# Spreading gain rows and weight row sums over the partitions: matmuls with ones, or a store and a broadcast load

### What is the reference?

```python
def rms_norm(x, g):
    return x * lax.rsqrt(jnp.mean(x * x, axis=-1, keepdims=True) + EPS) * g

def gmlp_mixer(h, w_in, b_in, ln_g, ln_b, w_s, b_s, w_out):
    u, v = jnp.split(jax.nn.gelu(h @ w_in + b_in), 2, axis=-1)
    v = layer_norm(v, ln_g, ln_b)                       # 16 groups of 128 features
    ws = w_s * jnp.tril(...)[None]                      # 16 x 128 x 128
    v = jnp.einsum('gts,bnsgc->bntgc', ws, v) + b_s.T[:, :, None]
    return (u * v) @ w_out

for layer in range(2):
    sh_m, sc_m, g_m, sh_f, sc_f, g_f = split(c_act @ ada_w[layer] + ada_b[layer], 6)
    y = mixer(modulate(rms_norm(x, pre_mix_g[layer]), sh_m, sc_m))
    x = x + g_m * rms_norm(y, post_mix_g[layer])
    y = swiglu(modulate(rms_norm(x, pre_ffn_g[layer]), sh_f, sc_f))
    x = x + g_f * rms_norm(y, post_ffn_g[layer])
```

### What does the change do?

The matmuls with ones are gone, with the diagonals and copies around them. The gain columns are stored from `bcol` to a row in device memory (1024 numbers, one 4-byte element at a time), and a second transfer loads this row into all 128 partitions. The row sums are reduced by VectorE from the untransposed weights, stored in the same way (2048 numbers) and loaded as a row of 8 KB into all partitions. SyncE issues these ten transfers between its weight loads, and waits there for the column and for the store. TensorE no longer waits for `gain_ready`; VectorE waits for the loads in `first_products` and `token_bias`.

```diff
@@ buffers
+        gain_d = nc.dram_tensor("gain_d", (4, D), F32, kind="Internal").ap()
+        row_d = nc.dram_tensor("row_d", (1, GW), F32, kind="Internal").ap()
+        row_sum = place("row_sum", [P, 16])
+        row_b = place("row_b", [P, 16, P], at=ph + 16 * K)
@@ SyncE
+            def gain_store(n):
+                sp.wait_ge(gain_col, n + 1)
+                with nc.allow_non_contiguous_dma(reason="a column per feature chunk"):
+                    sp.dma_start(gain_d[n].rearrange("(k p) -> p k", p=P), bcol[:]).then_inc(gain_moved, 16)
+
+            def gain_load(n):
+                sp.wait_ge(gain_moved, 32 * n + 16)
+                sp.dma_start(gain_row[:], gain_d[n:n + 1, :].broadcast_to([P, D])).then_inc(gain_moved, 16)
+
+            def rows_beside_v(i, j):
+                if (i, j) == (1, 1):
+                    sp.wait_ge(row_ready, 1)
+                    with nc.allow_non_contiguous_dma(reason="a column per group"):
+                        sp.dma_start(row_d[0].rearrange("(g t) -> t g", t=P), row_sum[:]).then_inc(row_moved, 16)
+                if (i, j) == (2, 0):
+                    sp.wait_ge(row_moved, 16)
+                    sp.dma_start(row_b[:].rearrange("p g t -> p (g t)"), row_d.broadcast_to([P, GW])).then_inc(row_moved, 16)
+                if (i, j) == (3, 1):
+                    gain_store(0)
-            load_stage(sp, "mlp_v", skip=2, unroll=True)
-            load_stage(sp, "mlp_u", unroll=True)
-            def load_out(name, slots):
+            load_stage(sp, "mlp_v", rows_beside_v, skip=2, unroll=True)
+            load_stage(sp, "mlp_u", lambda i, j: gain_load(0) if (i, j) == (0, 0) else None, unroll=True)
+            def load_out(name, slots, gain=None):
                 st = S[name]
                 for g in range(2):
                     for x in range(len(st.units[g])):
                         load_unit(sp, st, src_of[name], 0, g, x)
+                        if gain and (g, x) == (0, 4):
+                            gain_store(gain)
+                        if gain and (g, x) == (0, 6):
+                            gain_load(gain)
...
-            load_out("down0", {(0, 4 + n): 42 + n for n in range(6)})
+            load_out("down0", {(0, 4 + n): 42 + n for n in range(6)}, gain=1)
             load_stage(sp, "k")
+            gain_store(2)
...
-            for name in ("v", "q"):
-                load_stage(sp, name)
+            load_stage(sp, "v")
+            gain_load(2)
+            load_stage(sp, "q")
...
-            load_stage(sp, "down1")
+            load_out("down1", {}, gain=3)
@@ TensorE
-                pe.wait_ge(gain_ready, n + 1)
...
-            def spread_gain(n):
-
-                pe.wait_ge(bdiag_ready, n + 1)
-                for half in range(2):
-                    ins = pe.matmul(GAIN_BANKS[n][half], ones[:], gain_row[:, half * T:(half + 1) * T], start=True, stop=True)
-                ins.then_inc(gain_ps, 1)
...
-            def row_sums(q):
-                pe.matmul(R_BANKS[q], ones[:], ws_t[:, 4 * q:4 * q + 4, :].rearrange("p g t -> p (g t)"), start=True, stop=True).then_inc(r_ps, 1)
...
-                if (i, j, k) == (1, 1, 4):
-                    pe.wait_ge(wst_ready, 4)
-                    for q in range(3):
-                        row_sums(q)
-                if (i, j, k) == (2, 1, 4):
-                    pe.wait_ge(r_read, 1)
-                    row_sums(3)
-                if (i, j, k) == (3, 1, 4):
-                    pe.wait_ge(r_read, 4)
-                    spread_gain(0)
...
-                if (g, k) == (0, 4):
-                    spread_gain(1)
...
-                if (i, j, k) == (0, 1, 0):
-                    spread_gain(2)
...
-                if (g, k) == (0, 4):
-                    spread_gain(3)
@@ VectorE
-            def gain_diagonal(gain, gate_col):
-
-                dve.tensor_tensor(bcol[:], gate_col, gain, ALU.mult)
-                dve.drain()
-                dve.tensor_tensor(gain_row[:].rearrange("p (k n) -> p k n", k=DC), ident[:].unsqueeze(1).broadcast_to([P, DC, P]),
-                                  bcol[:].unsqueeze(2).broadcast_to([P, DC, P]), ALU.mult).then_inc(bdiag_ready, 1)
-
-            def gain_copy(n):
-                dve.wait_ge(gain_ps, n + 1)
-                dve.tensor_copy(gain_row[:, 0:T], GAIN_BANKS[n][0])
-                dve.tensor_copy(gain_row[:, T:D], GAIN_BANKS[n][1]).then_inc(gain_ready, 1)
-                dve.drain()
+            def gain_columns(gain, gate_col):
+
+                dve.tensor_tensor(bcol[:], gate_col, gain, ALU.mult).then_inc(gain_col, 1)
...
             def first_products(n):
 
+                dve.wait_ge(gain_moved, 32 * (n + 1))
...
             def token_bias(q):
-                dve.wait_ge(r_ps, q + 1)
-                src = (aux[:, 0, :], aux[:, 1, :], ms[:], aux[:, 0, :])[q]
+                dve.wait_ge(row_moved, 32)
                 for n in range(4):
                     g = 4 * q + n
-                    ins = dve.scalar_tensor_tensor(q_bias[:, g, :], src[:, n * P:(n + 1) * P], par_c[:, 50 + g:51 + g],
-                                                   q_bias[:, g, :], ALU.mult, ALU.add)
-                ins.then_inc(r_read, 1)
+                    dve.scalar_tensor_tensor(q_bias[:, g, :], row_b[:, g, :], par_c[:, 50 + g:51 + g],
+                                             q_bias[:, g, :], ALU.mult, ALU.add)
...
                 if (i, j) == (0, 1):
                     for q in range(4):
                         weights_copies(q)
+                    dve.tensor_reduce(row_sum[:], ws_raw[:], mybir.AxisListType.X, ALU.add).then_inc(row_ready, 1)
...
-            gain_diagonal(par_b[:, 48:56], mod[:, 40:48])
-            gain_copy(1)
+            gain_columns(par_b[:, 48:56], mod[:, 40:48])
```

More of the change, by code:

```diff
@@ L317, in build_program @@
             "sg_ready", "a_hi", "act_ready", "ws_masked", "wst_ps", "wst_ready"))
[L318 to L321, removed]
+        v_added, v_gelu, ln_moments, ln_std, v_norm = (sem(n) for n in (
+            "v_added", "v_gelu", "ln_moments", "ln_std", "v_norm"))
+        row_ready, row_moved, gain_col, gain_moved = (sem(n) for n in (
+            "row_ready", "row_moved", "gain_col", "gain_moved"))
+        mix_ps, mix_read, hsq_ready, hs_ps, hstd = (sem(n) for n in (
+            "mix_ps", "mix_read", "hsq_ready", "hs_ps", "hstd"))
         kq_ready, sw_zero, sw_split_hi, sw_split, f_ps, f_read = (sem(n) for n in (
@@ L337, in build_program @@
         out_act, last_inv = sem("out_act"), sem("last_inv")
-        mix_t, p_t, bdiag_ready, gain_ps, out_ready, hm_std, hm_scaled, diag_ready, ada_first_ps, v_norm_act, ln_ready, gain_ready = (sem(n) for n in (
-            "mix_t", "p_t", "bdiag_ready", "gain_ps", "out_ready", "hm_std", "hm_scaled", "diag_ready", "ada_first_ps", "v_norm_act", "ln_ready", "gain_ready"))
+        mix_t, p_t, out_ready, hm_std, hm_scaled, diag_ready, ada_first_ps, v_norm_act, ln_ready = (sem(n) for n in (
+            "mix_t", "p_t", "out_ready", "hm_std", "hm_scaled", "diag_ready", "ada_first_ps", "v_norm_act", "ln_ready"))
         S_PARTS = [[(0, 0), (0, 1), (1, 0), (1, 1)], [(2, 1), (2, 0), (3, 1), (3, 0)]]
@@ L509, in build_program @@
         OUT_BANKS = [[bank(0), bank(1), bank(2), bank(3)], [aux[:, 0, :], aux[:, 1, :], ms[:], ada_ps[:]]]
-        GAIN_BANKS = [(aux[:, 0, :], aux[:, 1, :])] * 2 + [(ms[:], ada_ps[:]), (aux[:, 0, :], aux[:, 1, :])]
         XB_BANKS = [(bank(0), aux[:, 0, :]), (bank(1), aux[:, 1, :]), (aux[:, 0, :], aux[:, 1, :]), (ms[:], ada_ps[:])]
@@ L1776, in wide_turned @@
                 pe.wait_ge(ada_ready, q + 1)
+                if (q, half) == (0, 0):
+                    pe.wait_ge(wst_ready, 4)
                 if q or half:
@@ L1860, in _ @@
             WS_BANKS = [aux[:, 0, :], aux[:, 1, :], ms[:], ada_ps[:]]
-            R_BANKS = [aux[:, 0, :], aux[:, 1, :], ms[:], aux[:, 0, :]]
-            def row_sums(q):
-                pe.matmul(R_BANKS[q], ones[:], ws_t[:, 4 * q:4 * q + 4, :].rearrange("p g t -> p (g t)"), start=True, stop=True).then_inc(r_ps, 1)
             def token_weights(i, j, k):
@@ L1891, in mix_tokens @@
                 if g == 0:
-                    pe.wait_ge(gain_ready, 1)
+                    pe.wait_ge(wst_ready, 4)
                 if g >= 2:
@@ L1945, in squares_behind @@
                 return after
-            def fox_gain(i, j, k):
-                if (i, j, k) == (0, 1, 0):
-                    spread_gain(2)
-            gemm("k", hh, hl, h_ready, CH["hkv"], squares_behind(0), unroll=True, before_chunk=fox_gain, n=1)
+            gemm("k", hh, hl, h_ready, CH["hkv"], squares_behind(0), unroll=True, n=1)
             def forget_gates(i, j):
@@ L1967, in fox_ahead @@
                 if (i, j, k) == (1, 1, 2):
-                    pe.wait_ge(gain_ready, 3)
                     first_scores(pe, fx)
@@ L1984, in _ @@
             gemm("gu1", hh, hl, h_ready, CH["h3"], n=2)
-            def last_gain(g, k):
```

(14 more changed lines are left out.)

### What does the profiler show before the change?

One profiled execution on the slowest core, in us unless ns is written; L12 is line 12 of the kernel. 1 busy time (PEld: TensorE's weight loads), 2 busy tenths in 40 slices (PEclk: granted clock), 3 DMA queues, 4 the chain that ended last, 5 costly groups with the idle time before them and its releaser, 6 DMA issues. The chain is left out here.

```text
span 1933.0 us, 27045 instructions
## 1 busy us (share of the span) xinstructions
PE 1894.0 (98%) x10410; PEld 1589.7 (82%) x10410; DVE 783.2 (41%) x1390; ACT 733.7 (38%) x1201; POOL 958.5 (50%) x550
## 2 busy tenths in 40 slices
PE   7999999999999999999999999999999999999998
PEld 4998888888888878988578888888786988776998
DVE  5666543543344235544735010110227770127213
ACT  4324324422222255455846222222344323347335
POOL 1435653555545435575634555554443443547652
PEclk9999999999999999999999999999999999999999
DMA  9555543656656323225513333323232334321232
GB/s 350 161 169 162 174 156 96 185 179 198 189 175 213 126 86 89 77 88 150 157 54 88 98 98 98 97 88 98 85 82 76 91 102 97 91 75 39 66 103 95
DMA packets 223718, 236.98 MB, mean 123 GB/s; under 512 B 16288, under 2 KB 184008, under 8 KB 223352
## 3 DMA queue, kind: packets, MB, share of 16 engines
q1 hardware_dynamic: 218784, 219.57, 37.6%
q10 hardware_dynamic: 4824, 15.88, 2.5%
HBM read 232.63 MB, written 2.79 MB: 122 GB/s over the span
## 5 line engine op out<-in xcount | busy, mean ns | idle before, releaser
L859 POOL TENSOR_TENSOR w_lo<-raw,w_hi 128x1024 fp32r<-128x1024 f32 (+1 forms) x296 | 718.4, 2441 | 498.8 <-ACT w_hi L852 483.3
L1594 PE MATMUL acc<-hh,w_hi 128*128 128x512 f32 (+1 forms) x1472 | 552.7, 375 | 6.4 <-POOL w_lo L859 3.7
L1594 PE MATMUL acc<-hh,w_lo 128*128 128x512 f32 (+1 forms) x1472 | 546.0, 371 | 0.0
L1594 PE MATMUL acc<-hl,w_hi 128*128 128x512 f32 (+1 forms) x1472 | 545.8, 371 | 0.0
L852 ACT ACTIVATE w_hi<-raw 128x1024 fp32r<-128x1024 f32 (+1 forms) x292 | 304.4, 1052 | 406.9 <-DMA raw<-in_ffn_w_down 158.1
L1594 PEld LDWEIGHTS acc<-hh,w_hi 128*128 128x128 f32 x1472 | 277.3, 188 | 63.6 <-issue 14.8
L1594 PEld LDWEIGHTS acc<-hh,w_lo 128*128 128x128 f32 x1472 | 277.3, 188 | 48.0
L1594 PEld LDWEIGHTS acc<-hl,w_hi 128*128 128x128 f32 x1472 | 277.5, 189 | 46.1 <-issue 0.2
L2186 DVE SCALAR_TENSOR_TENSOR ada_wide<-ada_raw,c_act,ada_wide 128x1024 f32<-128x1024 f32 x84 | 153.8, 1832 | 148.3 <-DMA ada_raw<-in_ada_w 117.8
L1594 PE MATMUL acc<-w_hi,hh 128*128 128x256 f32 x672 | 191.8, 285 | 0.0
L1594 PE MATMUL acc<-w_hi,hl 128*128 128x256 f32 x672 | 190.2, 283 | 0.0
(11 more groups left out here) (561 smaller groups left out, 2840.3 us busy)
## 6 DMA issues: line engine op xcount, KB each, us to landing
raw<-in_ffn_w_gu SPq DMA_DIRECT2D x176, 256.0 KB, 3.2
raw<-in_w_in SPq DMA_DIRECT2D x52, 512.0 KB, 3.6
ada_raw<-in_ada_w SPq DMA_DIRECT2D x50, 512.0 KB, 6.2
raw<-in_ffn_w_down SPq DMA_DIRECT2D x44, 512.0 KB, 3.6
raw<-in_a_w_in SPq DMA_DIRECT2D x32, 512.0 KB, 3.8
ada_raw<-in_ada_w ACTq DMA_DIRECT2D x30, 512.0 KB, 5.7
raw<-in_a_w_out SPq DMA_DIRECT2D x16, 512.0 KB, 3.6
ada_raw<-in_kv_ada_w SPq DMA_DIRECT2D x16, 512.0 KB, 5.4
```

The lines of the kernel that those rows point to most:

```text
L859: eng.tensor_tensor(w_lo[:, s, part, :], raw[:, s, part, :], w_hi[:, s, part, :].bitcast(F32), ALU.subtract).then_inc(w_split, 1)
L1594: ins = pe.matmul(out, w, x, start=first and n == 0, stop=last and n == len(pairs) - 1, skip_group_check=check)
```

### How fast was the old version?

| | |
|---|---|
| measured, median of 3 | 1935.28 us (1933.6 to 1939.02) |
| span of the profiled execution | 1933.0 us |
| busy: VectorE, ScalarE, GpSimd | 783.2 us (41%), 733.7 us (38%), 958.5 us (50%) |
| mean traffic to and from device memory | 123 GB/s |
| longest wait of TensorE's weight products for the low parts of the weights, all | 3.9 us in 5 waits |
| granted clock of TensorE | 0.9 or more of full speed in all 40 slices |

### What was predicted before the run?

The prediction took TensorE, busy 98% of the span, to bound the kernel. Removed matmuls less late weight loads, 10.3 - 0.5 = 9.8 us, took 1935.3 to 1925.5 us, range 1922 to 1932.

### Did it help?

The kernel now needs 1.2% more time.

The changed kernel takes 1959.12 us (median of 4 runs, 1958.43 to 1960.16) against 1936.75 us of the kernel before beside it: ratio 1.0125, 95% interval 1.0109 to 1.0141 (the two medians alone divide to 1.0116, which lies inside it). It is 22.4 us slower by the medians, 21 to 27 us by the interval, where 9.8 us faster was forecast.

A forecast was written before the change was run, and what follows sets the result against it.

The forecast's parts named there:

- The removed matmuls are worth 10.3 us: On TensorE, twelve fp32 matmuls of 128x512 for row sums and gains leave the queue, 0.86 us each: 10.3 us less.
- Small store: 3.6 us: Among the added transfers, a small store was taken to need 3.6 us, a 1 MB broadcast 6.3 us.
- stores that hold the queues: Rival: 4-byte stores hold DMA queues and SyncE over 15 us each, starving TensorE; about 1945 us, chance of slower 0.04.
- Some weight loads start a few microseconds late, 0.5 us: In the v stage, SyncE waits in order for the row sums, delaying some weight loads; 0.5 us off the gain.
- counted nothing on VectorE: VectorE loses diagonal products and copies and gains a reduction of some 2.5 us; off the path, so no time counted.

### Why was the prediction wrong?

**The main cause.** The change stores its columns to device memory number by number, 1,024 or 2,048 writes of 4 bytes each. Such a store took 11.7 us (the gains, in the median) or 11.8 us (the row sums) to land, and every other transfer of the core, on either queue, crawled until it had: between 74 and 86 us the core moved 27 GB/s in the mean where it had moved 183, and two loads of `ada_raw` landed after 16.0 us, not 6.6. With the same bytes stored as one piece per partition ("packed" from here on), and all waits and broadcast loads kept, the kernel took 1935.4 us and not 1959.1, at 0.9997 of the kernel before (0.9988 to 1.0007): some 22 us hang on that layout alone (22.4 us slower than the kernel before became 0.6 us slower). The other way round, the five scattered stores added to the kernel before, with nobody waiting for them, made it 16.3 us slower. By the Trainium skill, "DMA: Bandwidth & Descriptors", Specifications, transfers below 512 B make the engine read, modify and write; the 2,064 packets under 512 B in that stretch are of that kind, but so are the 128 pieces of 64 bytes that landed in 1.4 us, so the size limit alone doesn't tell the two apart, and no run here shows what happens in memory. The same page, in "Back-pressure in remote DMA", a section on transfers between cores, says that stalled writes stall the other queues of the same engine too; the loads on ScalarE's queue, held for 16.0 us by a store on SyncE's to the core's own device memory, look the same.

**"The removed matmuls are worth 10.3 us."** Right. Where nothing else changed, the stretches between the same products are shorter by about 0.86 us for each matmul (1.7 us for the two of the `k` stage). But only a part reached the end. With packed stores and nothing moved in memory the kernel was 7.3 us faster than before (ratio 0.9962, 0.9949 to 0.9974).

**"Small store: 3.6 us."** This is the term that failed, and with it the 0.5 us that the sum charged for all ten transfers, where the scattered stores cost some 22. I took it from a store of 32 KB in rows of 2 KB, and used it for one that moves a quarter or an eighth of the bytes in 1,024 or 2,048 pieces. It measured 11.8 us for the row sums; the same bytes in 128 pieces took 1.4. The layout decides, not the bytes. The prediction named stores that hold the queues as the way to be slower and gave it 4%, on no measurement at all, although no row showed a 4-byte store.

**"Some weight loads start a few microseconds late, 0.5 us."** I asked who waits for the store and looked at SyncE's order. SyncE's waits for the columns (8.0 and 8.6 us) cost nothing: they stayed in the packed run. The victims are transfers that have nothing to do with the change. And the weights were not the ones to check first, since they run two groups ahead: TensorE waited longest in front of transposes that need VectorE's sums of `ada_raw` (9.2 us and 6.0 us of its waits), though for late low parts of the weights too (7.6 us in six waits, where the kernel before had 3.9 in five). With the second gain's store moved behind the last `ada_raw` load of `down0`, that stage got 8.5 us back in the trace, and the whole kernel took 1954.4 us against 1959.1 (the traced execution was 3 us faster than that median). The like store beside `down1`, where no `ada_raw` is loaded, cost nothing that shows.

**What the idle time costs again.** With each idle stretch of 2.8 to 6.0 us the granted clock of TensorE falls to half for 3 to 7 us, and it stays there while TensorE works again. In the changed kernel's trace (window, length, busy, granted clock, DMA share, GB/s):

```profile
92.00:96.00 4.00, 4.00 (x22) 0.57 1.02 379
106.00:113.00 7.00, 3.59 (x17) 0.51 0.01 2
154.00:157.00 3.00, 2.68 (x7) 0.50 0.68 227
171.00:174.00 3.00, 3.00 (x8) 0.50 0.29 60
635.00:642.00 7.00, 4.81 (x14) 0.51 0.89 324
```

0.5 is the level of 1.2 GHz, 1.00 that of 2.4. The five stretches hold 18.1 us of busy time, so the lower clock costs at most half of that, some 9 us of the 22. The kernel before has no such stretch between its start and its end. Nor has the packed run, though TensorE stands idle there for 2.7 us once; with nothing moved in memory it does fall behind a wait as long (0.61 between 100 and 104 us).

**Not in the sum at all: where tiles lie.** The change places a tile of 64 bytes ahead of the big buffers. That line alone, on the kernel before, costs 4.7 us (ratio 1.0026, 1.0014 to 1.0039): the products of the four output projections start every 233.3 ns and not every 226.7. In the packed kernel, placing the tile elsewhere turned 0.6 us slower than before into 7.3 us faster, 7.9 us, of which the intervals leave some 3 us open either way.

**Nor that VectorE stands still beside GpSimd.** The prediction counted nothing on VectorE because it is only 41% busy. But in the `mlp_v` stage the transposes in TensorE's queue follow it closely. Twelve of its operations took 7.3 us with the row sums in SBUF and 3.2 us with them in PSUM. SBUF as such is not slower: ten of the twelve took 334 to 339 ns. The first two took 2.2 and 2.5 us, each until just after an operation of GpSimd ended, while with PSUM all twelve ran beside GpSimd's at 345 ns or less. This cost TensorE 2.9 us in the packed run.

Together: -10.3 for the matmuls, +4.7 for the moved tiles, +2.9 for the row sums and +21.8 for the scattered stores (22.4 less the 0.6 of the packed run) give +19.1 us; measured are +22.4. The remaining 3.3 us is the same that the packed run is over its own sum (-2.7 by the same terms, +0.6 measured). The intervals leave about 2 us open in the packed run and as much again in the 4.7, so nothing further can be read from it.

**What stays open.** How much of a store's price is its number of pieces and how much their distance in memory (the addresses of neighbouring pieces lie 512 bytes apart) was not tried: 1,024 and 2,048 pieces both took about 12 us, so the time doesn't simply grow with their number. Nor is it shown what the store waits for in the 9 us behind its last recorded packet. Why the row store costs 1.1 us when it is issued 7.5 us earlier is only argued: the loads behind it then have slack. In that run SyncE also doesn't wait for its landing (8.4 us in the changed kernel, with a weight load behind that wait), and no broadcast load follows, so these may have their share. What two operations of VectorE have to do with GpSimd is read from when they end, in five traces; no run took GpSimd's work away. Nor did a run tell which of the moved buffers changes the matmuls' pace; the stages that changed are those whose stationary inputs lie behind the tile.

### What carries over to other kernels?

Look at how many pieces a DMA is cut into before its bytes, and ask what else is in flight on any queue while it lands: in a kernel that streams its inputs, a store of 4 KB in 1,024 pieces was a pause of 7 to 10 us wherever something close behind it was needed. If a column has to become a row through device memory, write one piece per partition and let another step put it in order. And when a change adds a small tile, place it behind the large ones or over free space, and compare the pace of matmuls that should be untouched before looking for waits.

### What did the runs show of the hardware?

- A store of 8 KB in 2,048 pieces of 4 bytes took 11.8 us to land and one of the same size in 128 pieces of 64 bytes 1.4 us. The small packets are all recorded in the first 2.5 us; in the 9.5 us behind them the core moved 33 GB/s, and its other queue none for 12 us.
- The same fp32r matmuls (128x512 out) start every 226.7 ns or every 233.3 ns, and those of 128x256 every 120.0 ns or every 113.3 to 117.8 ns, when nothing but the place of buffers in SBUF changes, by 64 bytes. The same shift slows one kind and speeds up the other.
- A scalar_tensor_tensor of 128x128 took 334 to 345 ns with its first input in PSUM, beside GpSimd's work too. With all inputs in SBUF it took 334 to 342 ns when GpSimd did nothing, and 2.2 to 2.5 us, until 0.15 us after GpSimd's operation ended, when it did.
